# Masked value rows of the sample tokens: from ScalarE, eight operations per head, to GpSimd, one operation per head

### What does this kernel compute?

```python
# per head; s runs over the 8 tokens of one sample
b_last = b[:, :, -1:, :]
new_state = (jnp.exp(b_last[:, :, 0, :])[..., None] * state
             + jnp.einsum('bhsd,bhse->bhde', ki * jnp.exp(b_last - b), vi))
```

### Which lines change?

The loop of eight activations per head goes out of ScalarE's program. GpSimd's program gets one multiplication per head, of the head's value rows (broadcast over the samples) with the 64x8 sample mask (broadcast over the 128 columns), ahead of its only other early operation. The semaphores are the same. The decay arguments are written by VectorE before and after.

```diff
@@ ScalarE, in the loop over the units
-                if u + 1 in sample_at:
-                    h = sample_at[u + 1]
-                    if h == 0:
-                        act.wait_ge(sem("hv_ready"), H)
-                        act.wait_ge(sem("kt_psum"), 2 * TT)
-                    if h >= 2:
-                        act.wait_ge(sem("state0_psum"), h - 1)
-                    for b in range(NB):
-                        last = A(vmasks[h % 2][0:64, b, :], hv[0:64, 2, h * P:(h + 1) * P], ACT.Copy,
-                                 scale=const[0:64, C_SAMPLE + b:C_SAMPLE + b + 1])
-                    last.then_inc(sem("vmask_ready"), 1)
@@ GpSimd, after the store of the prepared matrices
+            pool.wait_ge(sem("hv_ready"), H)
+            pool.wait_ge(sem("kt_psum"), 2 * TT)
+            for h in range(H):
+                if h >= 2:
+                    pool.wait_ge(sem("state0_psum"), h - 1)
+                tt(vmasks[h % 2][0:64], bc(hv[0:64, 2, h * P:(h + 1) * P], 1, NB), bc(const[0:64, C_SAMPLE:C_SAMPLE + NB], 2, P),
+                   ALU.mult).then_inc(sem("vmask_ready"), 1)
```

### What did one profiled run look like?

One profiled execution on the slowest core, in us unless ns is written; L12 is line 12 of the kernel. 1 busy time (PEld: TensorE's weight loads), 2 busy tenths in 40 slices (PEclk: granted clock), 3 DMA queues, 4 the chain that ended last, 5 costly groups with the idle time before them and its releaser, 6 DMA issues.

```text
span 1632.0 us, 25725 instructions
## 1 busy us (share of the span) xinstructions
PE 1503.8 (92%) x10119; PEld 1240.4 (76%) x10121; DVE 1201.1 (74%) x1371; ACT 895.4 (55%) x941; POOL 59.7 (4%) x42
## 2 busy tenths in 40 slices
PE   6999887798999998879879999999999999999993
PEld 4999655667999997669757777777777777778772
DVE  5965465647787764684359888988888898888886
ACT  4665253214434334143267676858767785876772
POOL 0000000000000000000010000000000000000040
PEclk8999887898999999789969999999999999999997
DMA  9757443569744352634389999999999999999992
GB/s 330 169 188 231 164 155 104 207 194 353 278 136 143 135 181 66 227 104 163 132 317 342 362 401 351 380 355 382 379 363 399 348 387 345 386 378 364 399 364 81
DMA packets 230263, 438.32 MB, mean 269 GB/s; under 512 B 18837, under 2 KB 151718, under 8 KB 229800
## 3 DMA queue, kind: packets, MB, share of 16 engines
q1 hardware_dynamic: 213238, 404.71, 69.5%
q10 hardware_dynamic: 14226, 20.22, 3.5%
q0 software_dynamic: 2720, 12.26, 2.3%
HBM read 411.13 MB, written 26.02 MB: 268 GB/s over the span
## 4 chain that ended last, share of the span: by engine, by line
issue 46%; PE 36%; DVE 7%; DMA 4%; ACT 3%; POOL 3%; SPq 0%; POOLq 0%; ACTq 0%; DVEq 0%
PE PS L890 12%; PE PS L646 5%; PE PS L1048 3%; DVE arena L1666 3%; PE PS L840 2%; POOL arena L2422 2%; DMA ring<-in_ada_w 2%; PE PS L577 2%; PE PS L964 1%; PE PS L739 1%; PE PS L589 1%; DMA ring<-in_ffn_w_in 1%; PE PS L541 1%; PE PS L754 1%; PE PS L614 1%
## 5 line engine op out<-in xcount | busy, mean ns | idle before, releaser
L1148 PE MATMUL PS<-exact 128*112 128x512 f32 x2240 | 678.3, 383 | 3.4 <-DVE exact L1666 3.4
L1148 PEld LDWEIGHTS PS<-exact 128*112 128x112 f32 x2240 | 385.7, 175 | 113.6 <-issue 3.7
L1666 DVE TENSOR_TENSOR ringr<-ring,exact 128x2048 fp32r<-128x2048 f32 (+3 forms) x196 | 337.8, 1744 | 60.2 <-ACT exact L1428 36.9
L1666 DVE TENSOR_TENSOR xringr<-xring,exact 128x2048 fp32r<-128x2048 f32 (+1 forms) x160 | 342.0, 2179 | 40.9 <-ACT exact L1593 40.6
L1593 ACT ACTIVATE exact<-xring 128x2048 fp32r<-128x2048 f32 (+1 forms) x160 | 282.4, 1837 | 11.1 <-PE PS L1148 7.0
L1148 PE MATMUL PS<-xringr,exact 128*112 128x512 f32 (+1 forms) x640 | 245.2, 383 | 0.0
L1593 ACT ACTIVATE exact<-ring 128x2048 fp32r<-128x2048 f32 (+2 forms) x128 | 214.9, 1710 | 41.7 <-PE PS L1148 35.5
L1148 PE MATMUL PS<-ringr,exact 128*112 128x512 f32 x480 | 182.0, 379 | 0.0
L1666 DVE TENSOR_TENSOR arena<-arena 128x512 f32<-128x512 f32 (+11 forms) x217 | 127.5, 628 | 36.3 <-PE PS L809 15.6
L1428 ACT ACTIVATE exact<-ring 128x1024 fp32r<-128x1024 f32 (+1 forms) x68 | 70.5, 1038 | 132.5 <-PE PS L890 114.7
L1148 PEld LDWEIGHTS PS<-xringr,exact 128*112 128x112 f32 x640 | 112.4, 176 | 31.7
(11 more groups left out here) (286 smaller groups left out, 1751.3 us busy)
## 6 DMA issues: line engine op xcount, KB each, us to landing
xring<-in_moe_w_in SPq DMA_DIRECT2D x80, 1024.0 KB, 7.8
ring<-in_ada_w SPq DMA_DIRECT2D x48, 1024.0 KB, 6.9
ring<-in_moe_w_in SPq DMA_DIRECT2D x48, 1024.0 KB, 8.4
xring<-in_moe_w_out SPq DMA_DIRECT2D x48, 1024.0 KB, 6.8
ring<-in_moe_w_out SPq DMA_DIRECT2D x32, 1024.0 KB, 7.4
xring<-in_moe_w_in SPq DMA_DIRECT2D x32, 768.0 KB, 4.7
ring<-in_moe_w_in SPq DMA_DIRECT2D x32, 768.0 KB, 5.5
ring<-in_ffn_w_in SPq DMA_DIRECT2D x22, 1024.0 KB, 5.7
```

Of the source, the lines that this page charges most:

```text
L1148: last = pe.matmul(out, a[x], w[y], start=first and m == 0, stop=end and m == 2)
L1666: return V.tensor_tensor(out, a, b, op)
```

### What were the times without the change?

| what | value |
|---|---|
| median of 3 executions | 1636.5 us (1635.19 to 1643.5) |
| the profiled execution, its own time | 1633.93 us |
| its span in the profile | 1632.0 us, mean granted TensorE clock 0.945 |
| busy over the span | PE 92%, DVE 74%, ACT 55%, POOL 4% |
| 205 to 212 us, busy | PE 6.78, DVE 2.88, ACT 6.54, POOL 0 us; granted clock 0.73 |
| 212 to 229 us, busy | PE 13.77, DVE 16.51, ACT 12.10, POOL 0 us; granted clock 0.91 |
| 229 to 266 us, busy | PE 28.37, DVE 22.00, ACT 8.09, POOL 0 us; granted clock 0.73 |

### What did the forecast say?

In the first prompt tile the kernel was taken as bound by VectorE and its loop over TensorE's level products, without ScalarE. With 0 gained and about 1 us lost to contention, it forecast 1637.5 us, range 1631 to 1644 us.

### Did it help?

Slower: a run takes 0.51% more time than it did.

The changed kernel takes 1642.74 us (median; 1639.48 to 1649.23) against 1634.3 us for the kernel before, measured together: a ratio of 1.0051, 95% interval 1.0038 to 1.0064. It is slower, by 8.4 us.

A forecast was written before the change was run, and what follows sets the result against it.

The forecast's parts named there:

- the sum behind it: Whole kernel: 0 gained on ScalarE and about 1 us lost to contention, hence 1637.5 us.
- ScalarE's masking was off the path: First prompt tile: nothing waited for the 64 masking activations, and for head 2 ScalarE was ahead by some 4 us.
- The forecast's 25 us: ScalarE's work taken away by the change: 64 x 0.386 = 25 us, none of it on the path.
- GpSimd would be in time: First prompt tile: each GpSimd operation, 1.8 to 4.1 us, fits between two TensorE state products, 3.5 us apart at the closest.
- the forecast of 1.8 us from the 128x2048 one: One 64x1024 GpSimd operation costs about 1.8 us, taken from the uncontended 128x2048 operation of 3.62 us.
- the forecast's upper bound of 4.1 us: One 64x1024 GpSimd operation could take 4.1 us, from the 128x256 one of 1.03 us beside a busy VectorE.
- contention would cost 0.1 to 0.2 us an operation: VectorE's two-input operations beside GpSimd's eight: 0.1 to 0.2 us lost each, about 1 to 1.5 us in all.
- can be written well before 205 us: The masked rows for heads 0 and 1 can be written well before the first prompt tile's units begin, about 205 us.
- the two engines could exclude each other: Strongest way to the other side: VectorE stands still 1.8 us in each of eight operations, 1636.5 + 14 = about 1651 us.
- the 1636.5 us that the sum began with: The starting time to which the exclusion case added 14 us; the main forecast was 1637.5 us with about 1 us lost.
- what had been given a chance of 0.83: Whole kernel: the changed time lies within 0.5%, chance 0.83.
- what had been given 0.11: Whole kernel: the change makes it slower by over 0.5%, chance 0.11.

### Why the time lay in the range and the sum behind it did not hold

**The main cause.** A VectorE operation with both inputs in SBUF and a GpSimd operation that reads SBUF exclude each other: the one that comes second stands still until the other has ended. That is where the 8.4 us came from. Six 128x256 operations took 5.3 us in place of 2.1 beside the first two masked heads, and four groups of operations beside heads 2 to 6 lost 4.83 us together: 8.05 us of VectorE's time in all, and the rest of the kernel had to wait for it: TensorE waited 4.75 us in place of 1.53 behind the first collision, and from the old-state products to the end of the first prompt tile the later collisions added another 4.2 us, where kernels without them lost nothing. A 128x1024 operation of VectorE that met GpSimd took 2.92 us in place of 1.22 and ended 1.08 us after GpSimd's. With GpSimd filling the same rows and reading nothing, at the same places and for as long, VectorE kept its times and the kernel took 1.0004 (0.9981 to 1.0027) times the time of the kernel before; with the change it was 1.0051 (1.0038 to 1.0064). The Trainium skill, SBUF — State Buffer, section Who interferes with whom, says that a VectorE instruction with two SBUF inputs contends with a GpSimd instruction that reads SBUF, and not with one that only writes it; the runs agree. The same section calls what the two share an exclusive lock; the trace agrees, with VectorE's long operations ending a fixed 0.55 us (128x512) or 1.08 us (128x1024) after GpSimd's, and GpSimd's operation growing from 1.89 to 2.45 us where it met one of VectorE's.

**That ScalarE's masking was off the path: right.** The 18 us less on ScalarE gave nothing back, as the empty list of those who waited for the masking had said. (The forecast's 25 us added up single activations; eight of them, one behind the other, overlap and take 2.45 us, hence the smaller number.) The kernel with the masking left out and GpSimd writing only had the same relief of ScalarE and was no faster than before.

**That GpSimd would be in time: right.** One operation took 1.89 us, as the forecast of 1.8 us from the 128x2048 one had it, and 2.45 us at most beside a busy VectorE; the forecast's upper bound of 4.1 us was not reached, because it scaled up by columns what was a single wait for the end of one VectorE operation. TensorE waited for no masked row.

**That contention would cost 0.1 to 0.2 us an operation: wrong, by a factor of about seven.** This is the term that failed. It measured about 1 us an operation on the average (8.05 us in eight), 1.6 us each for heads 0 and 1, 0.35 to 1.7 us for heads 2 to 6, and none for head 7, which runs beside operations that read PSUM. The dearest place was one that the forecast did not look at: the rows of heads 0 and 1, which "can be written well before 205 us", were written at 175 us, when TensorE was waiting for VectorE. The forecast took its price from a group of three VectorE operations in the expert stage, 6.98 us in all, as if all had 2048 columns. The one beside GpSimd had 1792 and took 2.57 us where some 2.02 us is a fair estimate, so the same row, taken apart, had shown 0.55 us lost beside 1.03 us of GpSimd's time. By that ratio, eight operations of 1.9 us would have cost up to 8 us, and the forecast would have been about 1645.

**What was left out: TensorE's clock.** The early delay of 3.2 us on VectorE became 7.4 us at the start of the old-state products. TensorE waited 4.75 us for VectorE in place of 1.53, and its granted clock from 174 to 187 us was 0.74 in place of 1.00; two blocks of 32 conditioning products took 3.64 and 3.18 us in place of 1.9. The first of them goes with the longer wait. The second does not: with GpSimd only filling the rows the wait was 1.53 us, and that block took 3.18 us all the same. So about 2.8 of the 4.2 us that the clock cost go with the collision, and 1.4 us came without it; why the profile of the kernel before shows none of it, no run tells. With heads 0 and 1 written later, while VectorE idles, the ratio to the kernel before fell to 1.0021 (1.0 to 1.0042); with these two heads alone on GpSimd it was 1.0031 (1.0012 to 1.005). So the early collision is about three fifths of the loss and the later heads two fifths, as far as intervals of that width can tell. It is not us for us with VectorE's loss: the early 3.2 us cost about 5 us of the kernel's time and the later 4.83 us about 3.4, so that 8.05 us on VectorE and 8.4 us on the kernel are so close is in part chance.

**That the two engines could exclude each other: this is what happened.** It was named as the strongest way to a slower kernel, at 1.8 us for each operation and 1651 us. The mechanism was the right one. The price came out lower because the later heads' operations start when TensorE's sums are ready, and the first thing that VectorE then does, where it is not behind, is to read those sums from PSUM, for 1.22 us, which GpSimd does not disturb; heads 4 and 5, which met VectorE still at its SBUF work, cost the full 1.7 us each.

**That the time lay in the range: luck.** 1642.74 us is inside 1631 to 1644 us, but the loss was 8.4 us where 1 was forecast, and the kernel before took 1634.3 us in the comparison and not the 1636.5 us that the sum began with; from there the same loss would have given 1644.9 us, outside. The slowdown of 0.51%, with an interval of 0.38 to 0.64%, lies on the edge between what had been given a chance of 0.83 and what had been given 0.11.

**What stays open.** The profiled execution was 12.3 us late at the end of the first prompt tile and 9.7 us late at the output projection, and the end was 7.6 us late. The traces show other granted clocks in those stages; no run here tells how much of this is chance between executions. Each kernel has one profile, so the delays read from them, the clock's 2.8 and 1.4 us among them, stand on single executions.

### What carries over to other kernels?

Before work goes to GpSimd, ask what VectorE does at that moment. Where it reads both inputs from SBUF, as here, count nearly all of GpSimd's time as lost on VectorE (1.7 of 1.9 us); where it had one input in PSUM or idled, GpSimd cost it nothing here. Moving two of the GpSimd operations to such a moment took back about 5 of 8.4 us by the ratios, with one wait. And take a price from single operations: a line of the timeline that holds several shows the shape of the first and hides the one that stood still.

### What did the runs show of the hardware that was not expected?

- VectorE with two SBUF inputs and GpSimd reading SBUF took turns by whole operations: the long VectorE operations ended 0.55 us (128x512) or 1.08 us (128x1024) after GpSimd's end, however long they had lain beside it. GpSimd lost less, at most 0.56 us on 1.89, where it met a VectorE operation of 0.68 us.
- Two fills of 64x1024 by GpSimd, 0.94 us each, beside the same VectorE operations cost VectorE nothing (2.08 us for six, as before).
- Value rows read eight times over with a mask column repeated 128 times took GpSimd as long as a block read straight through (4.17 and 4.16 us for two operations beside VectorE).
- A wait of 4.75 us on TensorE in place of 1.53 was followed by work at the lower clock that cost 4.2 us, about 1.4 us of which was there after the short wait as well.
